# Issuing the own tile, the columns and the own rows from ScalarE's DMA queue at the start of an eight-core encoder layer

### What is the reference?

```python
xn = rmsnorm(x, norm_mix_pre)
h = xn @ w_in                      # columns k (256) and a (16) come first in the kernel
loga = log_sigmoid(a @ w_gate_up + b_gate) / 16
k_dec = k * exp(cum_end - cum)     # cum: running sums of loga in chunks of 64
...
x = x + rmsnorm(mix @ w_out, norm_mix_post)
x = x + rmsnorm(cross_attention(...), norm_x_post)
return x + rmsnorm((silu(gate) * up) @ w_down, norm_ffn_post)
```

### What does the change do?

Four loads leave SyncE's program and are issued by ScalarE, ahead of its table load: the two halves of the own transposed tile (256 KB each), the columns (20 KB) and the own rows (512 KB). SyncE now begins with the two halves of `wka` (544 KB each) and goes on with slab 0 (512 KB) and slab 1. Buffers, semaphores and waits stay as they are.

```diff
@@ SyncE
             for h in range(2):
                 ks = slice(h * KT // 2, (h + 1) * KT // 2)
-                sp.dma_start(actT_raw[:, ks, :], x_own_t[h].rearrange("p (k n) -> p k n", n=P)).then_inc(
-                    ownT_landed[h], 16)
-                if h == 0:
-                    sp.dma_start(cols[:, :], columns).then_inc(cols_landed, 16)
                 sp.dma_start(wka_raw[:, ks, :], w_ka[h].rearrange("p (k n) -> p k n", n=KA)).then_inc(
                     wka_landed[h], 16)
             slab(0)
-            sp.dma_start(res[:, :], x_own).then_inc(own_landed, 16)
             slab(1)
@@ ScalarE, ahead of the table load
+            for h in range(2):
+                ks = slice(h * KT // 2, (h + 1) * KT // 2)
+                act.dma_start(actT_raw[:, ks, :], x_own_t[h].rearrange("p (k n) -> p k n", n=P)).then_inc(
+                    ownT_landed[h], 16)
+                if h == 0:
+                    act.dma_start(cols[:, :], columns).then_inc(cols_landed, 16)
+            act.dma_start(res[:, :], x_own).then_inc(own_landed, 16)
             nc.scalar.add_instruction(mybir.InstLoadActFuncSet(name=nc.get_next_instruction_name(),
                                                                act_func_set_id=EXP_LN_TABLES))
```

### Where does the old version spend its time?

The page is one execution under the profiler, slowest core; times in us unless marked ns, Lnnn a source line. Parts: engine busy times, 40 slices in busy tenths (PEclk is TensorE's granted clock), DMA queues, the critical chain, the costliest instruction groups (busy, mean ns, idle before and its releaser), DMA issues.

```text
span 297.9 us, 4408 instructions; the slowest of 8 cores (296.3 to 297.9 us)
## 1 busy us (share of the span) xinstructions
PE 280.8 (94%) x1644; PEld 246.8 (83%) x1644; DVE 237.1 (80%) x320; ACT 222.0 (75%) x344; POOL 36.1 (12%) x76
## 2 busy tenths in 40 slices
PE   4599998999999999999999999999999999999991
PEld 4499897988898789899888889868888888888881
DVE  0557768899968998988977864959999989999803
ACT  2699688997969978949945845759999678988500
POOL 3024446342001200011000000010000000000001
PEclk9789999999999999999999999999999999999997
DMA  6999943343688999998799499999999999999101
GB/s 139 319 339 341 319 163 142 141 143 143 182 312 246 322 270 367 386 327 272 264 238 334 187 283 320 280 309 343 349 332 279 328 363 327 340 354 349 70 0 70
DMA packets 13830, 78.89 MB, mean 265 GB/s; under 512 B 1648, under 2 KB 2032, under 8 KB 6640
## 3 DMA queue, kind: packets, MB, share of 16 engines
q1 hardware_dynamic: 13808, 78.60, 80.4%
HBM read 78.07 MB, written 0.52 MB: 264 GB/s over the span
## 4 chain that ended last, share of the span: by engine, by line
PE 71%; DVE 6%; ACT 4%; issue 2%; POOL 0%; POOLq 0%; DVEq 0%; ACTq 0%
PE ps L1176 23%; PE ps L1177 23%; PE ps L1178 23%; DVE low L887 3%; PE ps L1339 3%; ACT high L589 1%; DVE low L885 1%; ACT high L587 1%; DVE res L977 1%; ACT junk L670 0%; ACT L776 0%; ACT sq_junk L581 0%; DVE mix L1078 0%; DVE kd_lo L962 0%; PE ps L1397 0%
## 5 line engine op out<-in xcount | busy, mean ns | idle before, releaser
L887 DVE SCALAR_TENSOR_TENSOR low<-raw,cols,high 128x512 fp32r<-128x512 f32 (+3 forms) x80 | 72.8, 973 | 6.9 <-ACT high L589 6.9
L885 DVE TENSOR_TENSOR low<-raw,high 128x1024 fp32r<-128x1024 f32 x56 | 67.2, 1242 | 6.0 <-ACT high L587 5.6
L1176 PE MATMUL ps<-high,actT_hi 128*128 128x512 f32 (+1 forms) x184 | 70.2, 381 | 0.0
L1177 PE MATMUL ps<-high,actT_lo 128*128 128x512 f32 (+1 forms) x184 | 69.2, 376 | 0.0
L589 ACT ACTIVATE high<-raw,cols 128x512 fp32r<-128x512 f32 (+3 forms) x80 | 64.9, 884 | 5.4 <-PE ps L1178 2.9
L587 ACT ACTIVATE high<-raw 128x1024 fp32r<-128x1024 f32 x56 | 56.2, 1053 | 10.5 <-DMA raw<-in_weights 10.1
L1178 PE MATMUL ps<-low,actT_hi 128*128 128x512 f32 (+1 forms) x144 | 54.4, 378 | 0.0
L1176 PEld LDWEIGHTS ps<-high,actT_hi 128*128 128x128 f32 x184 | 34.6, 188 | 6.7 <-issue 0.2
L1177 PEld LDWEIGHTS ps<-high,actT_lo 128*128 128x128 f32 x184 | 34.6, 188 | 5.8
L1178 PEld LDWEIGHTS ps<-low,actT_hi 128*128 128x128 f32 x144 | 27.1, 188 | 5.2
L887 DVE SCALAR_TENSOR_TENSOR low_extra<-raw_extra,cols,high 128x1024 fp32r<-128x1024 f32 (+1 forms) x20 | 22.3, 1175 | 0.3 <-ACT high L589 0.3
(11 more groups left out here) (210 smaller groups left out, 590.8 us busy)
## 6 DMA issues: line engine op xcount, KB each, us to landing
raw<-in_weights SPq DMA_DIRECT2D x46, 1024.0 KB, 10.3
raw_extra<-in_weights SPq DMA_DIRECT2D x10, 1024.0 KB, 10.5
raw<-in_x_tiles SPq DMA_DIRECT2D x14, 512.0 KB, 16.6
raw_extra<-in_w_ffn_c SPq DMA_DIRECT2D x4, 768.0 KB, 11.1
raw<-in_w_ffn_c SPq DMA_DIRECT2D x4, 768.0 KB, 12.4
wka_raw<-in_w_ka SPq DMA_DIRECT2D x2, 544.0 KB, 8.5
mem_raw<-in_mem SPq DMA_DIRECT2D x1, 1024.0 KB, 18.9
actT_raw<-in_x_own_t SPq DMA_DIRECT2D x2, 256.0 KB, 5.0
```

What stands on the lines that cost most here:

```text
L885: ins = nc.vector.tensor_tensor(lo_of(s)[:, cs], raw_of(s)[:, cs], hi, ALU.subtract)
L887: ins = nc.vector.scalar_tensor_tensor(out=lo_of(s)[:, cs], in0=raw_of(s)[:, cs], scalar=g, in1=hi, op0=ALU.mult, op1=ALU.subtract)
L1176: nc.tensor.matmul(dst, fh, mh, start=first, stop=False, skip_group_check=True)
L1177: nc.tensor.matmul(dst, fl, mh, start=False, stop=False, skip_group_check=True)
```

### How long did it take before?

| what | before |
|---|---|
| time, median of 3 (lowest to highest) | 300.39 us (299.95 to 320.22) |
| profiled execution's own time | 299.62 us |
| its span, slowest core (all cores) | 297.9 us (296.3 to 297.9) |
| TensorE matmul busy | 280.8 us, 94% |
| VectorE busy | 237.1 us, 80% |
| ScalarE busy | 222.0 us, 75% |
| moved by DMA | 78.89 MB, mean 265 GB/s |
| hardware DMA queue's packets | 80.4% of 16 engines' span |
| TensorE in the chain that ended last | 71% of the span |

### What was expected?

The prediction took the kernel's start as bound by the key weights' arrival. Issuing saved against bytes sharing the engines gave 0 at the first half and about +0.6 us at the second, stretched by the clock: 300.9 us, range 298.0 to 303.8.

### What happened to the run time?

New time over old: 1.0052, so slower.

| what | before | after |
|---|---|---|
| time, median of 10 runs | 299.94 us | 301.75 us |
| ratio to before, 95% interval | 1 | 1.0052 [1.0041, 1.0063] |
| span of the profiled execution, slowest core | 297.9 us | 299.4 us |
| TensorE matmul busy | 280.8 us | 281.3 us |
| mean granted clock of the cores | 0.982 to 0.998 | 0.981 to 0.998 |

The account below looks back on a forecast made before the run.

Parts of the forecast that it names:

- The sum: At TensorE's start: issuing saved against bytes of the other queue passing first; 0 at the first half, about +0.6 us at the second.
- The start is bound by arriving loads, and a shift goes through to the end: Kernel start: ScalarE idles 4.77 us for key weights, TensorE's products begin at 10.07 us; then nearly always busy, so shifts persist.
- The change saves 0.9 us of issuing ahead of the weights: SyncE's queue at the start: two issues, 0.9 us, leave from ahead of the weights' first half; -0.9 us for each half.
- The two queues get equal bytes, so the first half shifts by 0 and the second by +0.6 us: DMA engines at the start: equal bytes per queue delay the weights' halves by +1.0 and +1.5 us, against -0.9 us each.
- The columns may land later and gate ScalarE's first scaling: ScalarE's first scaling at the start: the columns may land later than before and gate it; no size given.
- The own rows are pulled ahead of the weights: DMA queues at the start: own rows, unneeded until the first x tile is split, come ahead of key weights; no separate size.
- ScalarE's issuing and table load fit into its idle time: ScalarE before its first split: issuing and table load cost about 2 us, inside its 4.77 us idle.
- The lower clock stretches what waits: TensorE between 10 and 15 us: its clock, 0.59 of full, stretches whatever waits; no separate size.
- The other side, small packets let the weights through sooner and give 297 us: Kernel start: TensorE starts 2 us earlier, its 1.22 us gap closes, low-clock stretch shortens; about 297 us, no separate chance.

### Why was the prediction right, and which step missed?

"First product" is TensorE's first real matmul, on the own tile's first half, and "second group" its first one on the second half; an x tile is one of the other tiles that follow.

The main cause of the 0.52% (medians 301.75 against 299.94 us, ratio 1.0052 [1.0041, 1.0063]): loads that TensorE's first product needs were put into a second queue which shares the same DMA engines with the key weights nearly row for row, behind one another, so they arrive late. On core 4, the slowest of the changed kernel, the columns, 20 KB, took 9.4 us from issue to landing instead of 3.1, and the own tile's second half 11.6 instead of 6.6. The first product began at 11.0 us instead of 9.2 (mean of eight cores) and the second group at 14.6 instead of 12.1. With the columns alone given back to SyncE, as its first load, the first product began at 9.1 us again and the ratio was 1.0020 [1.0003, 1.0038]. The second group still began at 13.2 us, now waiting for the weights' second half (12.0 us instead of 10.8, mean): the own tile had landed by 8.4 us on every core, and beside that half travelled the own rows (landing at 11.7 to 13.0 us). That the own rows make up this remaining part is read from the trace and was not tried by a run.

The forecast, 300.9 us, lay 0.9 us under the measured median, and part of that nearness is luck. The sum put the shift of TensorE's start at +0.6 us where +2.4 us were measured, and let it go through whole where 1.4 us of it were left at about 134 us (mean of eight cores), so two wrong sizes worked against each other. The range of 298.0 to 303.8 us would have held many other courses too.

- *The start is bound by arriving loads, and a shift goes through to the end.* Right in kind; the passing through was not whole: the x tiles began 2.3 us later (mean), the time grew by 1.6 us by the ratio. A part was taken up by waits that the kernel before had anyway: on core 4 TensorE had idled 1.19 and 0.80 us for the low parts of the first two x tiles and no longer did, so that a second group 2.9 us late became 1.6 us from 29 to 134 us, and 1.7 us in the span (297.7 to 299.4).
- *The change saves 0.9 us of issuing ahead of the weights.* Right for the first half, issued at 0.79 instead of 1.70 us. Ahead of the second half three loads left SyncE's queue, so it was issued at about 1.2 instead of 2.64 us, 1.4 us earlier; with that the sum's own rule would have given +0.1 us and not +0.6. It was worth nothing either way: the weights landed sooner and then waited for the columns and the own tile.
- *The two queues get equal bytes, so the first half shifts by 0 and the second by +0.6 us.* This step missed, and it is the one that sized the sum. The queues got nearly equal numbers of rows: 111 and 100 packets but 0.42 and 0.04 MB between 6 and 8 us on core 4. The weights with their 4.25 KB rows kept most of the bytes and landed 1.1 and 1.3 us sooner than before (6.8 and 9.5 us instead of 7.9 and 10.8, means of eight cores); the sufferers were the small loads. TensorE's first product and second group shifted by +1.8 and +2.4 us, set by those.
- *The columns may land later and gate ScalarE's first scaling.* This was named beside the sum but not priced; it was the actual gate of the first half on all eight cores. For the second half no such gate was named, though on all eight cores ScalarE waited for the own tile's second half and not for the weights.
- *The own rows are pulled ahead of the weights.* In the changed kernel they were last in ScalarE's queue and the weights came sooner all the same. That they can delay is shown for the kernel before with this load alone moved to ScalarE's queue, as its first: the first product started at 10.7 us instead of 9.2 (mean) and the ratio was 1.0014 [0.9996, 1.0032], a loss seen in the timeline but not resolved in the time.
- *ScalarE's issuing and table load fit into its idle time.* Right: on core 4 the table load ended at 4.6 us, 2.6 us later than before and not about 2, and ScalarE still idled 3.1 us after it.
- *The lower clock stretches what waits.* The stretch was there (0.59 and 0.72 of full on core 4 between 10 and 15 and between 15 and 20 us, where the kernel before had 1.00) but cost little: with six more warming matmuls the granted clock was 1.00 on all eight cores, the ratio was still 1.0058 [1.0032, 1.0083], and at about 134 us the cores stood at 134.9 us in the mean instead of 135.1.
- *The other side, small packets let the weights through sooner and give 297 us.* Half of it happened: the weights did come sooner, by 1.1 and 1.3 us. It could not help, as the same product needs the small loads too.

What stays open: a later repetition of the changed kernel gave 1.0022 [0.9991, 1.0052], so the size of the loss in the whole time is known from the first comparison alone. In the traces it repeats: the first transposition of `res` starts at 133.7 us in the kernel before and at 135.1 us in both profiles of the changed one (means of eight cores). How many rows an engine takes from one queue at a time was not seen, and a kernel with only the own rows given back to SyncE was not tried.

### What carries over to other kernels?

A second issuing engine gives a second place in line, not more bandwidth: on core 4 the engines moved 280 and 297 GB/s between 5 and 10 and between 10 and 15 us before, 263 and 292 after. Here both queues advanced nearly row for row, so a load behind another in the second queue waited for as many large rows to pass, however small it was. The smallest thing that everything needs did best as the first load of the queue with the large loads (first product at 9.1 us); first in the second queue it only handed the late turn to the next load there (11.7 us, means of eight cores). Large rows help in the second queue: the own tile as one load of 4 KB rows landed whole at 7.7 us (mean) instead of 12.6, though the starts did not gain by it, as the columns still held the first product. Loads that are needed late are best kept out of the second queue at the start; this last is argued from the own rows' move alone. To price such a move count rows ahead in both queues, then look at every operand of the first product, not only at the largest.

### What did the runs show of the hardware?

- 20 KB in 160-byte rows took 9.4 us to land in the second queue, behind 256 KB, and 3.1 us when they stood behind the same load in the one queue (core 4). Between 6 and 8 us the second queue moved 0.04 MB in 100 packets.
- The own tile as 128 rows of 4 KB landed at 7.7 us in the mean of eight cores, and its first half as 128 rows of 2 KB at 6.8 us on the same chip (7.0 us in the first comparison), all issued at 0.79 us: twice the bytes cost some 1 us.
- ScalarE's fourth issue, the own rows, took 1.12 us on core 4 while the first three took 0.41 to 0.45 us, and the table load began at 3.34 us. With the columns on SyncE the own rows' issue was the third and took 0.45 us, and the table load began at 2.19 us.
- A gap before the first product did not always lower the clock: on core 2 of the changed kernel TensorE idled 2.48 us and the granted clock stayed at 1.00 from 10 to 20 us, while on core 4 after 3.78 us it was 0.59 and 0.72 of full from 10 to 15 and 15 to 20 us, on core 0 after 2.25 us 0.61 and 0.71, and on core 0 of the kernel before, after 1.68 us, 0.66 from 10 to 20 us. So the length of the gap alone does not tell.
